# The low parts of the first 26 pieces of U: adding DMAs in place of GpSimd's subtraction

### What is the reference?

```python
q = (xc @ wq).reshape(tc, H, 2, PEER_HALF)
s = jnp.einsum('thpd,hpnd->thpn', q, subkeys)
sv, si = lax.top_k(s, K)                       # per half, 16 of 128
cand = (sv[:, :, 0, :, None] + sv[:, :, 1, None, :]).reshape(tc, H, K * K)
best, pos = lax.top_k(cand, K)
eidx = jnp.take_along_axis(cidx, pos, axis=-1)
gates = jax.nn.softmax(best, axis=-1)
act = jax.nn.gelu(jnp.einsum('td,thkd->thk', xc, u_tab[eidx]), approximate=False)
y = jnp.einsum('thk,thkd->td', gates * act, v_tab[eidx])
```

### What was edited?

For the pieces 56 to 81 ScalarE first writes the negated high part into `w_lo` and then the high part into `w_hi`. GpSimd, told that the negated part is there, issues a DMA that reads the same piece of U from HBM a second time and adds it to `w_lo` in SBUF. TensorE waits for the high part and for that DMA. `raw` of such a piece is free once the high part is written. The counts of `lo_ready` leave these 26 pieces out, and VectorE's wait for GpSimd's last subtraction goes.

```diff
+ADDED = range(UP, UP + POOL_PIECES)
...
+def lo_count(m):
+
+    return m + 1 - sum(1 for a in ADDED if a <= m)
...
             def load_piece(m):
 
-                if m >= RING:
-                    sp.wait_ge(lo_ready, m - RING + 1)
+                if m - RING in ADDED:
+                    sp.wait_ge(hi_ready, m - RING + 1)
+                elif m >= RING:
+                    sp.wait_ge(lo_ready, lo_count(m - RING))
                 sp.dma_start(raw[:, m % RING], piece_src(m)).then_inc(raw_landed[m % RING], 16)
...
-            def split_lo(m):
-                pool.wait_ge(hi_ready, m + 1)
-                nc.gpsimd.tensor_tensor(w_lo[:, m % RING], raw[:, m % RING], w_hi[:, m % RING].bitcast(F32), ALU.subtract) \
-                    .then_inc(lo_ready, 1)
...
-            pool.wait_ge(lo_ready, UP)
-            for m in range(UP, UP + POOL_PIECES):
-                split_lo(m)
+            for m in ADDED:
+                pool.wait_ge(neg_ready, m - UP + 1)
+                pool.dma_start(w_lo[:, m % RING], piece_src(m), accum_op=ALU.add).then_inc(lo_added[m % RING], 16)
...
                 if m >= RING:
                     act.wait_ge(piece_used, m - RING + 1)
+                if m in ADDED:
+                    copy(w_lo[:, m % RING], raw[:, m % RING], scale=-1.0).then_inc(neg_ready, 1)
                 copy(w_hi[:, m % RING], raw[:, m % RING]).then_inc(hi_ready, 1)
...
                 m = UP + 2 * g + e
-                pe.wait_ge(lo_ready, m + 1)
+                if m in ADDED:
+                    pe.wait_ge(hi_ready, m + 1)
+                    pe.wait_ge(lo_added[m % RING], 16 * ((m - UP) // RING + 1))
+                else:
+                    pe.wait_ge(lo_ready, lo_count(m))
...
-            dve.wait_ge(lo_ready, UP + POOL_PIECES)
```

More of the change, by code:

```diff
@@ L267, in layer @@
         hi_ready, lo_ready = sem("hi_ready"), sem("lo_ready")
+        neg_ready = sem("neg_ready")
+        lo_added = [sem(f"lo_added{s}") for s in range(RING)]
         piece_used = sem("piece_used")
@@ L1125, in v_ready @@
             def v_ready(v):
-                pe.wait_ge(lo_ready, VP + v + 1)
+                pe.wait_ge(lo_ready, lo_count(VP + v))
                 pe.wait_ge(wsplit_lo, v + 1)
```

### What did one profiled run look like?

One profiled execution on the slowest core, in us unless ns is written; L12 is line 12 of the kernel. 1 busy time (PEld: TensorE's weight loads), 2 busy tenths in 40 slices (PEclk: granted clock), 3 DMA queues, 4 the chain that ended last, 5 costly groups with the idle time before them and its releaser, 6 DMA issues.

```text
span 1034.8 us, 18050 instructions
## 1 busy us (share of the span) xinstructions
PE 1009.2 (98%) x6895; PEld 933.7 (90%) x6895; DVE 777.4 (75%) x1583; ACT 513.2 (50%) x756; POOL 324.1 (31%) x206
## 2 busy tenths in 40 slices
PE   8999999997999999999999999999999999999995
PEld 7999889897999999999999999988888888888784
DVE  7878888865699598887577888766666867776666
ACT  5685656526444544445444443444545454545442
POOL 2001000010787477777778777100010000000002
PEclk9999999998999999999999999999999999999999
DMA  9879858765455587777666666566779678887651
GB/s 359 343 265 376 295 181 300 253 201 191 158 168 183 156 204 184 187 178 186 173 152 150 149 153 149 164 215 219 215 222 328 225 247 269 266 270 223 215 183 41
DMA packets 96583, 222.29 MB, mean 215 GB/s; under 512 B 27504, under 2 KB 45936, under 8 KB 95728
## 3 DMA queue, kind: packets, MB, share of 16 engines
q1 hardware_dynamic: 74048, 207.41, 61.2%
q0 software_dynamic: 22160, 13.71, 8.2%
q10 hardware_dynamic: 288, 0.01, 0.0%
HBM read 210.53 MB, written 10.55 MB: 214 GB/s over the span
## 4 chain that ended last, share of the span: by engine, by line
PE 91%; DVE 5%; ACT 2%; issue 1%; ACTq 0%; DVEq 0%
PE px L1121 34%; PE pw L834 16%; PE pw L835 16%; PE pw L836 16%; PE px L1097 3%; DVE w_lo L1172 1%; PE px L1066 1%; PE px L898 1%; PE px L834 1%; ACT w_hi L545 1%; PE px L835 1%; PE px L836 1%; PE pv L834 0%; PE pv L835 0%; PE pv L836 0%
## 5 line engine op out<-in xcount | busy, mean ns | idle before, releaser
L545 ACT ACTIVATE w_hi<-raw 128x1024 fp32r<-128x1024 f32 x312 | 328.6, 1057 | 322.6 <-PE px L1121 156.7
L1172 DVE TENSOR_TENSOR w_lo<-raw,w_hi 128x1024 fp32r<-128x1024 f32 x286 | 348.7, 1226 | 145.7 <-ACT w_hi L545 140.4
L834 PE MATMUL pw<-a_hi,w_hi 128*128 128x256 f32 x1280 | 367.4, 287 | 2.3 <-DVE a_lo L1433 2.3
L835 PE MATMUL pw<-a_lo,w_hi 128*128 128x256 f32 x1280 | 362.7, 283 | 0.0
L836 PE MATMUL pw<-a_hi,w_lo 128*128 128x256 f32 x1280 | 362.6, 283 | 0.0
L517 POOL DMA_INDIRECT gates_spill<-gate,place x128 | 230.5, 1801 | 80.6 <-issue 46.5
L834 PEld LDWEIGHTS pw<-a_hi,w_hi 128*128 128x128 f32 x1280 | 246.1, 192 | 4.0 <-DVE a_lo L1433 2.7
L835 PEld LDWEIGHTS pw<-a_lo,w_hi 128*128 128x128 f32 x1280 | 246.2, 192 | 0.1
L836 PEld LDWEIGHTS pw<-a_hi,w_lo 128*128 128x128 f32 x1280 | 246.0, 192 | 0.0
L1121 PE MATMUL px<-w_hi,ws_hi 128*128 128x512 f32 x512 | 159.5, 390 | 2.3 <-DVE ws_lo L1624 2.3
L1121 PE MATMUL px<-w_lo,ws_hi 128*128 128x512 f32 x512 | 159.0, 389 | 0.0
(11 more groups left out here) (339 smaller groups left out, 1160.8 us busy)
## 6 DMA issues: line engine op xcount, KB each, us to landing
raw<-in_u SPq DMA_DIRECT2D x128, 512.0 KB
raw<-in_v SPq DMA_DIRECT2D x128, 512.0 KB
raw<-in_ws SPq DMA_DIRECT2D x56, 512.0 KB
ada<-in_w_ada SPq DMA_DIRECT2D x32, 512.0 KB, 7.0
gates_spill<-zero POOLq DMA_DIRECT2D x16, 512.0 KB, 6.8
g_row<-gates_spill SPq DMA_DIRECT2D x128, 64.0 KB, 4.5
ada<-in_ada SPq DMA_DIRECT2D x6, 1024.0 KB, 10.9
raw<-in_w SPq DMA_DIRECT2D x7, 768.0 KB, 10.8
```

Source lines behind the costliest of these rows:

```text
L545: return nc.scalar.activation(out, in_, ACT.Copy, **kw)
L834: nc.tensor.matmul(out, lh, rh, start=start and x == 0, stop=False)
L835: nc.tensor.matmul(out, lh, rl, start=False, stop=False)
L1172: v.tensor_tensor(w_lo[:, m % RING], raw[:, m % RING], w_hi[:, m % RING].bitcast(F32), ALU.subtract).then_inc(lo_ready, 1)
```

### How fast was the old version?

| | |
|---|---|
| time, median of 3 runs | 1038.98 us (1038.09 to 1040.04) |
| profiled execution: its time, its span | 1036.59 us, 1034.8 us |
| busy over the span | PE 98%, DVE 75%, ACT 50%, POOL 31% |
| chain that ended last | PE 91%, DVE 5%, ACT 2% |
| bytes moved by DMAs | 222.29 MB, mean 215 GB/s |
| busiest of 40 slices | 376 GB/s |

### What did the forecast say?

TensorE set the pace at 2.89 us a piece; the longer turn of four buffers would make it 3.57 to 3.82 us, adding 18 to 24 us over 26 pieces to 1039 us: 1060 us, range 1044 to 1092 us.

### What happened to the run time?

Change in run time: +2.0%.

With the change the kernel takes 1059.93 us (median, 1058.95 to 1062.09) against 1039.51 us in the same runs: a ratio of 1.0203, 95% interval 1.0186 to 1.0220, or 20.4 us more. The profiled span goes from 1034.8 to 1057.2 us, 22.4 us more: the profiled execution of the kernel before (1036.59 us) was a quicker one than the median.

The account below looks back on a forecast made before the run.

Parts of the forecast that it names:

- Main cause: In U's first 26 pieces, adding transfers lengthen each buffer's turn to 14.3 to 15.3 us, costing 18 to 24 us.
- Nothing to win from a freed GpSimd: In U's first 26 pieces, removing GpSimd's hidden subtractions, 26 x 2.40 us, gives nothing back by itself.
- The size of the landing: Adding transfers of 512 KB for U's first 26 pieces: 10 to 11 us from issue to landing, 7.3 us left.
- What makes it long: U's four buffers: a landing of 10 to 11 us makes the turn 3.57 to 3.82 us a piece.
- The doubled load: Stretch from 300 us: two read streams ask for about 1.1 of the DMA engines, and the old value is fetched too.
- double price of the adding: Adding transfers of U's first 26 pieces might cost double; held by the range's upper end, 1092 us.
- The other terms of the turn: Each buffer of U's first 26 pieces: 2.9 us matmuls, 1.06 us for the high part, about 0.3 us signals.
- The clock: Interruptions may lower TensorE's clock in U's first 26 pieces; held by the range's upper end, 1092 us.
- The scatter only moves along: The scatter and V only move along with the delay of U's first 26 pieces; no size of their own given.

### Why was the prediction right, and which of its steps missed?

The forecast was 1060 us, 18 to 24 us slower; 1059.9 us was measured, 20.4 us slower.

- **Main cause: right.** The low parts of 26 pieces of U come from DMAs that read 512 KB again and add it to SBUF, and TensorE, which had been busy without a gap, now waits for them: busy for 102.8 instead of 120 us from 260 to 380 us. With the negated copy kept and GpSimd adding in place of the DMA the kernel took 1038.5 us (ratio 0.9998), so all of the loss hangs on these DMAs. They fill the 16 DMA engines: a piece then needs 2.6 us of them for the adding transfer and 1.4 for the plain load, 4.0 us, where TensorE's matmuls need 2.89 us.
- **Nothing to win from a freed GpSimd: right.** Its 26 subtractions of 2.40 us never held TensorE up. Their time became waiting.
- **The size of the landing: right, with luck.** 10 to 11 us were forecast and 10.6 were measured, against about 6.5 us that the turn could bear (4 x 2.89 = 11.6 us, less the 5.1 us that the rest of the turn takes: 15.7 - 10.6). But the forecast stood between two rows, 6.8 us for GpSimd's writes and 11.9 us for its reads from HBM, without a working, and the latter were two loads late in the kernel, from 771 us on, that spread one row of 4 KB over 128 partitions. A plain read of a piece by GpSimd landed in 7.1 us even beside the full loads. That reads are slow was not the reason; the adding and the full engines were.
- **What makes it long: half right.** The prediction treated the landing as a given length and the turn of the four buffers as what sets the pace, and named the doubled DMA load beside it. The runs put the load first. With the negated copy left out and the issue put earlier, 1.5 us fell out of each turn, but the landing grew from 10.7 to 11.7 us, the engines stayed at 270 GB/s, and the kernel took 1057.7 us instead of some 1050. A landing of fixed length would have given the 10 us back; full engines did not.
- **The doubled load: the share was right, the price of the adding was not worked out.** The prediction scaled the engines' busy share of 0.55 to 1.1 and added that the old value must be fetched too. With the second read plain instead of adding, the engines were indeed full (1.01, at 340 GB/s) and needed 3.1 us a piece, 1.07 times the 2.89 us. Yet this costs little: the kernel took 1040.7 us, 0.14% more than before. What makes it dear is the adding, 5.0 us per MB instead of 3.4: 4.0 us a piece. Of the 20 us some 19 go with it. The prediction left a double price of the adding to the upper end of its range. (A share scaled up from a half-loaded stretch is rough: the same plain loads took 0.543 x 70 / 12.22 = 3.1 us per MB before the change, and 2.7 or 2.5 us beside the adding or the plain second reads.)
- **Neither half alone does it.** With the adding DMAs whole but only an eighth of each first load, the kernel took 1042.5 us and the landing 6.8 us. The engines were busy for 1.03 of the time even then, so a share of 1 does not show a loss by itself; the time that they need for a piece does.
- **The other terms of the turn: undersized.** The prediction counted 2.9 + 1.06 + 0.3 us beside the landing; the chain shows 5.1 us, with 0.47 us before ScalarE's copy, 0.28 before the DMA's start and 0.14 after its end, and a little around the matmuls. So the pace was 3.9 us a piece instead of 3.57 to 3.82. From the first of the 26 pieces to the last TensorE went on by 3.87 us a piece (269.67 to 366.48 us, 25 steps). By the prediction's sum, 26 x (3.87 - 2.89), that is 25.5 us, more than the 22.4 us by which the profiled span grew. Two things that the prediction left out went the other way: the first piece was there in time, and matmuls that score keys, four ahead of each of three pieces, filled the wait there. So there were 22 pauses and not 26. That the deviations nearly cancelled is luck.
- **The clock: no part in it.** It was left to the upper end of the range. The granted clock was 1.00 in each stretch from 260 to 380 us.
- **The scatter only moves along: right for the end.** The prediction had GpSimd's scatter of the gates move along with the delay and add nothing. The first of its 128 indirect DMAs started 22.3 us later (374.5 instead of 352.2 us), the last 15.6 us later (664.1 instead of 648.5), and the span grew by 22.4 us.

The Trainium skill, DMA: Bandwidth & Descriptors, section "Rules for kernel authors", says of spreading DMAs over issuing engines that it "Doesn't help — they all run on the same 16 DMA engines and interleave". By that rule a second stream from GpSimd takes from the loads that SyncE issues, and the trace agrees: GpSimd's adding DMAs landed in 10.7 us beside the full loads and in 6.8 us beside an eighth of them. The same section says that an accumulating DMA reads its destination and writes it later; the trace fits that with 5.0 us of the engines per MB against 3.4 us for a plain second read by the same engine, though no run here shows the steps inside a transfer.

What stays open: why the landing was still 8.8 us when only every second piece had an adding DMA and the engines were busy for 0.89 of the time. That kernel took 1052.6 us, with a turn of 14.0 us, so there the turn set the pace and not the average load. Bursts of load beside the adding transfer don't show as the reason: three such transfers in a row took 8.3, 8.8 and 9.4 us while the engines were busy for 0.98, 0.94 and 0.85. An adding MB took 6.0 us of the engines there instead of 5.0, so its price depends on something that no run isolates. More than four buffers weren't tried.

### What carries over to other kernels?

Work moved from an idle engine to the DMA engines is paid for on the busiest shared unit: sum the engine time per piece over all streams, with an adding transfer at 1.5 to 1.9 times a plain one (5.0 us per MB against 3.4 and 2.7 here), and set it against the period of the engine that sets the pace. An excess of a few per cent was nearly free over 26 pieces here (3.1 us against 2.89), one of 4.0 us was not. Then set the landing under load against the slack of one turn of the ring, since either of the two can bind. To tell which, shorten the turn and see whether the landing grows by what was taken out.

### What did the runs show of the hardware that was not expected?

- An adding DMA from HBM into SBUF held all 16 engines for 5.0 us per MB beside plain loads, 5.4 us per MB nearly alone, and 6.0 us per MB where every second piece was added. Loads plus adding DMAs moved a steady 272 GB/s by the profile's count, loads plus plain second reads 340 GB/s.
- Issuing an adding DMA of 512 KB kept GpSimd busy for 0.86 us, a plain one for 0.53 us (13.8 us for 26).
- Landing of the same adding DMA was 6.8, 8.8, 10.7 and 11.7 us (medians) in four kernels that differed in what ran beside it and in when it was issued.
- The engines were full, with busy shares of 1.01, 1.03 and 1.04, at 340, 196 and 272 GB/s: with plain loads only, with nearly only adding DMAs, and with both.
